# Layer norm of the convolution module: channel sums on GpSimd, one matrix product each for mean and variance

### What is the reference?

```python
def layernorm(x, g, b):
    xf = x.astype(jnp.float32)
    mu = jnp.mean(xf, axis=-1, keepdims=True)
    var = jnp.mean(jnp.square(xf - mu), axis=-1, keepdims=True)
    y = (xf - mu) * lax.rsqrt(var + EPS) * g.astype(jnp.float32) + b.astype(jnp.float32)
    return y.astype(x.dtype)

def conformer_conv(u, w_dw, b_dw, ln_g, ln_b):
    glu = u[..., :CONF_WIDTH] * jax.nn.sigmoid(u[..., CONF_WIDTH:])
    c = causal_dwconv(glu, w_dw) + b_dw.astype(glu.dtype)      # 31 taps
    c = layernorm(c, ln_g, ln_b)
    return jax.nn.silu(c)

    # in the layer
    x = x + (jnp.concatenate([y_dn, y_cf], axis=-1) @ w_out[l]).astype(x.dtype)
    h = rmsnorm(x, norm_ffn[l])
```

### Which lines change?

GpSimd adds blocks 0 and 1 to blocks 2 and 3 (128 x 512 elements out) and then the two halves (128 x 256), once for the convolution's output and once for its squares. The mean and the variance are then one product each in place of four accumulating ones. On TensorE the mean stands behind the first gated projection unit and the variance behind the second. On VectorE the subtraction of the mean stands behind part 0 of the convolution, and the multiplication by the reciprocal deviation behind part 1, right ahead of the first gating multiplication.

```diff
     csq = sb("conv_squares", [P, CB, G_TOK])
+    pair_sum = [sb(f"ln_pair_sum{k}", [P, 2, G_TOK]) for k in range(2)]
+    all_sum = [sb(f"ln_block_sum{k}", [P, G_TOK]) for k in range(2)]
...
+    c_added, sq_added = Signal(sem("p2_c_added"), 2), Signal(sem("p2_squares_added"), 2)
...
 
         def body(it):
             s = it.s
-            if it.out:
-                conv.after(eng, s - 1)
-                if it.steady or s >= 2:
-                    centred.after(eng, s - 2)
-                for b in range(CB):
-                    ins = eng.matmul(mean_v, mean_w[:, :], C[1 - it.p][:, b, :], start=(b == 0), stop=(b == CB - 1))
-                ins.then_inc(mean_full.sem, 1)
             if it.proj:
                 h_taken.after(eng, s + 1)
                 glu_unit(it, 0)
             if it.out:
-                c_sq.after(eng, s - 1)
+                c_added.after(eng, s - 1)
+                if it.steady or s >= 2:
+                    centred.after(eng, s - 2)
+                eng.matmul(mean_v, mean_w[:, :], all_sum[0][:, :], start=True, stop=True).then_inc(mean_full.sem, 1)
+            if it.proj:
+                glu_unit(it, 1)
+            if it.out:
+                sq_added.after(eng, s - 1)
                 if it.steady or s >= 2:
                     v_ln.after(eng, s - 2)
-                for b in range(CB):
-                    ins = eng.matmul(var_v, mean_w[:, :], csq[:, b, :], start=(b == 0), stop=(b == CB - 1))
-                ins.then_inc(var_full.sem, 1)
+                eng.matmul(var_v, mean_w[:, :], all_sum[1][:, :], start=True, stop=True).then_inc(var_full.sem, 1)
             if it.proj:
-                for b in range(1, 4):
+                for b in range(2, 4):
                     glu_unit(it, b)
 
             def out_tile(j):
...
                 for j in range(2):
                     eng.scalar_tensor_tensor(out=h2[:, j, :], in0=x2[it.p][:, j, :], scalar=x2rs[:, j:j + 1],
                                              in1=nf_bc[:, :], op0=ALU.mult, op1=ALU.mult).then_inc(h2_nrm.sem, 1)
+            if it.conv and it.proj:
+
+                glu.after(eng, s)
+                if it.steady or s >= 1:
+                    conv.after(eng, s - 1)
+                eng.tensor_copy(G[1 - it.p][:, :, 0:HIST], G[it.p][:, :, G_TOK:]).then_inc(hist.sem, 1)
+
+            ends = (4, 9, 17, 25, 30, 31) if not it.steady and s == 0 else (4, 8, 11, 13, 15, 19, 23, 28, 31)
+
+            def part(n):
+                if n < len(ends):
+                    t0 = ends[n - 1] if n else 0
+                    convolve(it, t0, ends[n] - t0)
+
+            part(0)
             if it.out:
                 mean_full.after(eng, s - 1)
                 c = C[1 - it.p]
                 eng.tensor_tensor(c[:, :, :], c[:, :, :], mid(mean_v, CB), ALU.subtract).then_inc(centred.sem, 1)
-            if it.conv and it.proj:
-
-                glu.after(eng, s)
-                if it.steady or s >= 1:
-                    conv.after(eng, s - 1)
-                eng.tensor_copy(G[1 - it.p][:, :, 0:HIST], G[it.p][:, :, G_TOK:]).then_inc(hist.sem, 1)
-
-            ends = (4, 9, 17, 25, 30, 31) if not it.steady and s == 0 else (4, 8, 11, 13, 15, 19, 23, 28, 31)
-
-            def part(n):
-                if n < len(ends):
-                    t0 = ends[n - 1] if n else 0
-                    convolve(it, t0, ends[n] - t0)
-
-            part(0)
+            part(1)
             if it.out:
                 v_rs.after(eng, s - 1)
                 c = C[1 - it.p]
                 centred.after(eng, s - 1)
                 eng.tensor_tensor(c[:, :, :], c[:, :, :], mid(vrs[:, :], CB), ALU.mult).then_inc(c_nrm.sem, 1)
-            part(1)
             glu_unit(it, 0)
             part(2)
             glu_unit(it, 1)
...
         eng.wait_ge(params_in, 16 * N_PARAMS)
         over_steps(eng, body)
 
+    def pool(eng):
+        def block_sum(g, k, src, made, full):
+            if g is not None:
+                full.after(eng, g)
+            eng.tensor_tensor(pair_sum[k][:, :, :], src[:, 0:2, :], src[:, 2:4, :], ALU.add).then_inc(made.sem, 1)
+
+        def total(g, k, made):
+            made.after(eng, g, 1)
+            eng.tensor_tensor(all_sum[k][:, :], pair_sum[k][:, 0, :], pair_sum[k][:, 1, :], ALU.add).then_inc(made.sem, 1)
+
+        def body(it):
+            s = it.s
+            if it.out:
+                before = s - 2 if it.steady or s >= 2 else None
+                conv.after(eng, s - 1)
+                block_sum(before, 0, C[1 - it.p], c_added, mean_full)
+                total(s - 1, 0, c_added)
+                c_sq.after(eng, s - 1)
+                block_sum(before, 1, csq, sq_added, var_full)
+                total(s - 1, 1, sq_added)
+
+        over_steps(eng, body)
+
     def started(name, program):
         def run(eng):
             for s in ahead[name]:
...
-    programs = dict(sync=sp, tensor=pe, scalar=act, vector=dve)
+    programs = dict(sync=sp, tensor=pe, scalar=act, vector=dve, gpsimd=pool)
...
             eng.wait_ge(env["consts_in"], 16)
             passes[0]["gpsimd"](eng)
             meet(eng, 1)
+            passes[1]["gpsimd"](eng)
             meet(eng, 2)
             passes[2]["gpsimd"](eng)
             meet(eng, 3)
```

More of the change, by code:

```diff
@@ L1068, in conformer_pass @@
         vector=[x_nrm, h2_nrm, centred, c_nrm, glu, conv, x2_sum, logit, hist],
-        gpsimd=[])
+        gpsimd=[c_added, sq_added])
     env["x2_out"], env["h2_out"], env["logit"] = x2_out, h2_out, logit
@@ L1359, in body @@
                                              in1=nf_bc[:, :], op0=ALU.mult, op1=ALU.mult).then_inc(h2_nrm.sem, 1)
[L1360 to L1363, removed]
             if it.conv and it.proj:
@@ L1379, in body @@
             if it.out:
+                mean_full.after(eng, s - 1)
+                c = C[1 - it.p]
+                eng.tensor_tensor(c[:, :, :], c[:, :, :], mid(mean_v, CB), ALU.subtract).then_inc(centred.sem, 1)
+            part(1)
+            if it.out:
                 v_rs.after(eng, s - 1)
```

### Where does the old version spend its time?

One profiled execution on the slowest core, in us unless ns is written; L12 is line 12 of the kernel. 1 busy time (PEld: TensorE's weight loads), 2 busy tenths in 40 slices (PEclk: granted clock), 3 DMA queues, 4 the chain that ended last, 5 costly groups with the idle time before them and its releaser, 6 DMA issues.

```text
span 2760.7 us, 32136 instructions
## 1 busy us (share of the span) xinstructions
PE 2537.8 (92%) x10966; PEld 1737.2 (63%) x10967; DVE 1312.2 (48%) x2713; ACT 687.5 (25%) x1211; POOL 416.9 (15%) x409
## 2 busy tenths in 40 slices
PE   7999999999999879999997709999999999999998
PEld 6889898989999768666764404444444444444443
DVE  3466565656656678998999221222222221221212
ACT  1231313223132322222221201222222222222222
POOL 0112211112211110000000051111111111111111
PEclk9999999999999989999998759999999999999999
DMA  4000000000000411111112266776656567779993
GB/s 172 16 2 23 24 1 24 1 24 24 1 24 1 145 34 39 69 69 69 69 54 78 96 185 226 266 264 255 249 213 243 205 246 277 272 266 343 346 336 143
DMA packets 90203, 372.17 MB, mean 135 GB/s; under 512 B 12016, under 2 KB 26352, under 8 KB 65520
## 3 DMA queue, kind: packets, MB, share of 16 engines
q1 hardware_dynamic: 60688, 273.14, 27.6%
q0 software_dynamic: 29408, 97.62, 9.5%
HBM read 299.39 MB, written 71.34 MB: 134 GB/s over the span
## 4 chain that ended last, share of the span: by engine, by line
PE 63%; DMA 15%; DVE 8%; issue 8%; ACT 3%; POOL 2%; POOLq 0%; SPq 0%; DVEq 0%; ACTq 0%
PE bank L394 10%; PE bank L1780 7%; PE bank L1761 6%; PE bank L1765 6%; PE bank L1142 6%; PE bank L1177 6%; DMA out<-normed_sums,entries_now 5%; DMA residual_rows<-x_rows,entries_now 4%; DVE conv_out L1333 3%; PE bank L492 3%; PE bank L512 2%; PE bank L516 2%; PE bank L407 2%; DMA expert_w<-in_w_down 2%; DMA expert_w<-in_w_gate 2%
## 5 line engine op out<-in xcount | busy, mean ns | idle before, releaser
L394 PE MATMUL bank<-hT,mixer_weights 128*128 128x256 f32 x1536 | 363.9, 383 | 0.0
L1761 PE MATMUL bank<-expert_w,gathered_T 128*128 128x512 f32 x736 | 334.0, 608 | 28.1 <-DMA expert_w<-in_w_down 26.7
L1780 PE MATMUL bank<-expert_w,hidden_T 128*128 128x512 f32 x736 | 328.1, 599 | 12.7 <-DVE hidden_T L1855 12.7
L1765 PE MATMUL bank<-expert_w,gathered_T 128*128 128x512 f32 x736 | 323.4, 592 | 0.0
L394 PEld LDWEIGHTS bank<-hT,mixer_weights 128*128 128x128 f32 x1536 | 279.9, 190 | 31.2
L1761 PEld LDWEIGHTS bank<-expert_w,gathered_T 128*128 128x128 f32 x736 | 141.4, 194 | 215.7 <-issue 215.7
L1765 PEld LDWEIGHTS bank<-expert_w,gathered_T 128*128 128x128 f32 x736 | 139.8, 190 | 176.0 <-issue 176.0
L1780 PEld LDWEIGHTS bank<-expert_w,hidden_T 128*128 128x128 f32 x736 | 136.0, 190 | 175.5 <-issue 154.0
L1864 DVE SCALAR_TENSOR_TENSOR sum_rows<-bank,entries_now,residual_rows 128x512 f32<-128x512 f32 x92 | 66.7, 749 | 289.2 <-DMA residual_rows<-x_rows,entries_now 190.9
L1142 PE MATMUL bank<-hT,mixer_weights 128*128 128x256 f32 x896 | 198.8, 383 | 0.8 <-ACT hT L1230 0.7
L1333 DVE SCALAR_TENSOR_TENSOR conv_out<-glu,dw_taps,conv_out 128x256 f32<-128x256 f32 x480 | 192.8, 486 | 0.0
(11 more groups left out here) (278 smaller groups left out, 3387.8 us busy)
## 6 DMA issues: line engine op xcount, KB each, us to landing
expert_w<-in_w_gate SPq DMA_DIRECT2D x64, 1024.0 KB, 7.5
expert_w<-in_w_up SPq DMA_DIRECT2D x64, 1024.0 KB, 7.6
expert_w<-in_w_down SPq DMA_DIRECT2D x64, 1024.0 KB, 7.7
x_group<-in_x SPq DMA_DIRECT2D x16, 1024.0 KB, 5.3
residual<-in_x SPq DMA_DIRECT2D x8, 1024.0 KB, 9.0
x_rows<-x_mixed SPq DMA_DIRECT2D x8, 1024.0 KB, 5.1
h_rows<-h_ffn SPq DMA_DIRECT2D x8, 1024.0 KB, 6.8
mixer_weights<-in_w_in SPq DMA_DIRECT2D x3, 2048.0 KB, 16.7
```

What stands on the lines that cost most here:

```text
L394: ins = eng.matmul(dst[:, (q // 2) * G_TOK:(q // 2 + 1) * G_TOK], w_sb[:, k, c * P:(c + 1) * P], hT[:, k, :], start=(k == 0), stop=(k == K ...
L1761: ins = eng.matmul(bG[:, :], xT[:, k, :], wg[half][:, k, :], start=(k == 0), stop=(k == KD - 1))
L1765: ins = eng.matmul(bU[:, :], xT[:, k, :], wu[half][:, k, :], start=(k == 0), stop=(k == KD - 1))
L1780: ins = eng.matmul(bY[n][:, :], haT[:, q, :], wd[half][:, q, n * HALF:(n + 1) * HALF], start=(q == 0), stop=(q == KE - 1))
```

### What were the times without the change?

| what | value |
|---|---|
| time, median of 3 | 2768.33 us (2761.18 to 2771.44) |
| the profiled execution's own time | 2762.37 us |
| span of its trace | 2760.7 us |
| convolution pass in the trace | begins at about 1025 us |
| TensorE busy, 1160 to 1210 us | 50.00 of 50.00 us, granted clock 1.00 |
| VectorE busy, 1160 to 1210 us | 45.75 of 50.00 us |
| VectorE, one step (h_ffn at 1189.54 to the end of the last x_mixed at 1250.70) | 61.2 us, of it 1.27 us idle |
| convolution instruction on VectorE (128 x 256) | 486 ns mean, 6.42 us for 16 in a row |
| sigmoid on ScalarE (128 x 256) | 384 ns mean |
| GpSimd busy, 1010 us to 1460 us | 0.00 us |

### Did it help?

Slower: a run takes 1.1% more time than it did.

With the change the kernel takes 2794.60 us (2788.50 to 2801.83, four runs) against 2764.76 us (2756.77 to 2771.44, four runs) for the kernel before beside it: 1.011 times as long, 95% interval 1.0066 to 1.0154. It is slower by about 30 us, inside the range forecast and slower as forecast.

The account below looks back on a forecast made before the run. VectorE, not TensorE, was to set the convolution pass's pace: 59.9 + 4.0 + 1.9 = 65.8 us a step, 67.5 with GpSimd's hold. Step-by-step differences came to +17 us, 2785 us, 8 times in 10 between 2770 and 2796.

Parts of the forecast that it names:

- TensorE's saving is real but does not set the pace: Convolution pass: shorter statistics save TensorE 2.65 us a step, 18.5 us over seven steps, but TensorE stops setting the pace.
- VectorE now waits 4.0 us for SiLU, table load and sigmoid, which part 1 of the convolution had hidden: Between the multiplication by the deviation and the first gating, VectorE stands idle 4.0 us a step for ScalarE.
- The 1.9 us for ScalarE's row norm at the step's end come into the open, so that VectorE's cycle without GpSimd is 65.8 us: At the step's end VectorE needs ScalarE's 1.9 us row norm, formerly mostly hidden: 59.9 + 4.0 + 1.9 = 65.8 us.
- GpSimd's sums hold VectorE 1.7 us a step: In part 1 of the convolution, GpSimd's sums of the squares slow VectorE by 1.7 us, making a step 67.5 us.
- The loop's jump hides part of it: In the convolution pass, the loop's jump and the step at a lower clock hide part of VectorE's longer cycle.
- The sums of the output are free: GpSimd's sums of the convolution's output fall into the step's end, where VectorE idles; no cost was counted.
- +5.5 us ahead of the first regular step, +2 us behind the last: First and last terms of the step-by-step forecast: +5.5 us, and +2 us where the last step's sums form a serial chain.
- the forecast step total of +9.9 us: Regular steps between the two ends, forecast against the trace as +3.8, +0.2, +3.5, +0.1, +1.5 and +0.8 us.

### Why was the prediction right in its direction and range, and where a step missed?

The main cause of the slowdown: GpSimd's sum of the squares is shut out by VectorE. VectorE issues 16 convolution instructions, both of whose inputs lie in SBUF, without a gap, and GpSimd's addition of 128 x 512 elements, 1.27 us when VectorE leaves it alone, lasted 6.29 us in six of the eight cases. The variance then comes late for two engines: TensorE stands still up to 9.7 us for the sum, and VectorE waits up to 4.2 us for the deviation. The chain that ended last ran from the logits over h_ffn, the squares, the held sum and the rest of TensorE's list to the next logits, 69.1 us. With the variance alone put back as four products on TensorE, VectorE's wait vanished, a middle step (from one h_ffn to the next on VectorE) fell from 70.2 to 65.9 us, the pass took 544.3 us as in the kernel before and not 569.3 us, and the kernel took 2764.56 us, 1.0014 times the kernel before (0.9985 to 1.0042), against 1.011 for the change. That the two SBUF inputs are what matters was not tried by itself. It is read from the same sum on the convolution's output: at 1200.17 us it ran for 0.5 us beside a VectorE instruction that reads PSUM, and took 1.26 us.

Point by point:

- *TensorE's saving is real but does not set the pace.* Right. Two instructions stand for eight for each statistic, and TensorE has less to do; but the kernel with the variance back on TensorE, whose mean is still one product, only ties with the kernel before.
- *VectorE now waits 4.0 us for SiLU, table load and sigmoid, which part 1 of the convolution had hidden.* Right in size: 4.01, 3.95, 4.01, 3.95 and 3.86 us in five steps. As a cost it did not count in the changed kernel: with the convolution's part 2 ahead of the first gating it was gone, but VectorE then waited about 4.7 us for the logits, the steps with the sum held took 68.4 to 75.2 us (67.2 to 74.4 with the change alone), and the kernel took 2783.86 us (ratio 1.0097, 1.0060 to 1.0135). It counts once the variance is back on TensorE: there the same move took the pass from 544.3 to 534.8 us.
- *The 1.9 us for ScalarE's row norm at the step's end come into the open, so that VectorE's cycle without GpSimd is 65.8 us.* Right as a sum: with both statistics on TensorE in the new order the steps took 65.9 us and the kernel 2765.44 us. In the changed kernel itself the row norm is mostly hidden again, because the steps are longer and TensorE's logits come later than it.
- *GpSimd's sums hold VectorE 1.7 us a step.* This step failed. It was drawn from the DeltaNet pass, where GpSimd was at work first and a VectorE instruction took 1.49 instead of 0.48 us. In the changed kernel VectorE's run of 16 is already going when the squares are ready, and in six of seven cases GpSimd waited for the whole run. Only the first time, at 1076.28 us, did it go as forecast: the sum took 1.54 us and VectorE's 16 instructions 7.91 instead of 6.42 us. In the six others the price was 3.9 to 4.2 us of waiting for the deviation, and TensorE's list came late besides: 70.2 us for a middle step, where 67.5 was forecast. With part 1 of the convolution twice as long the sum took 12.62 us in four steps. With part 1 moved behind the multiplication by the deviation, so that nothing ran beside the sum, it took 1.26 to 1.28 us in all eight and the kernel 2773.11 us, some 18 us less than with the change.
- *The loop's jump hides part of it.* Right in kind: the step with the jump grew by 2.6 us, its neighbours by 6.5 and 6.2.
- *The sums of the output are free.* Right: 1.27 us each, and a kernel without them took the same steps.
- *+5.5 us ahead of the first regular step, +2 us behind the last.* Both missed: +1.5 and -2.8 us. In the last step, where TensorE had stood idle, the shorter product counts after all: the variance took 3.78 us for eight instructions before (1.73 us in a middle step) and 1.22 us for two after, and the first half of the output projection 16.97 and 15.44 us.

So the forecast step total of +9.9 us was in the trace +26.2, and the two ends gave back 8.8 us of what was forecast for them: 17 us in all against 24.9 us in the pass and 29.8 us in the medians. The range held because the first miss was partly covered by the second, and that is in part luck: 2794.60 us lies 1.4 us inside its end of 2796 us, and the measured difference of 29.8 us is more than the 27.7 us by which that end lies above the 2768.33 us from which it was reckoned. The kernel before came out at 2764.76 us with the fourth run. The 5 us by which the medians differ more than the pass are not explained; the kernels scatter by more than that.

The Trainium skill says in "SBUF — State Buffer", under "Who interferes with whom", that a VectorE instruction with two SBUF inputs contends with a GpSimd instruction that reads SBUF, and that one with at most one SBUF input (outside the modes that use both ports) does not. Under "SBUF: two separate sides" it says that whichever of the two starts first has the shared ports for its whole instruction while the other blocks. The trace agrees that it is all or nothing, and a sum beside a VectorE instruction with a PSUM input was not held. Where GpSimd got in early, six times of 21 in the three runs with work over the sum, the length fits too: 1.54 us are the rest of the VectorE instruction then under way and the sum's own 1.27 us. In the 15 others it does not fit. By that rule GpSimd would have got in after one VectorE instruction, at most 0.5 us, and it waited through the rest of a run of 16, or of 32, although the next VectorE instruction is recorded as starting 0.33 us behind the sum. The measurement decides for the length of the wait. Whether the ports were ever free within the run the trace does not show: its instructions last 0.48 us and start every 0.40 us, so each is recorded as begun before the one ahead has ended.

### What carries over to other kernels?

Work laid over a wait helps only if it does not stop the engine that is waited for. Before moving an addition to GpSimd, look at what VectorE does at that moment: next to an unbroken run of two-input SBUF instructions the addition can last as long as the run. The work then hides next to nothing of the wait (4.18 us left with 6.33 us of work laid over it, 4.98 us with none) and does more over another wait, here the sigmoid's 4.0 us. And before taking a wait out, see whether the chain that ended last runs over it: the sigmoid's wait could go and the step stayed near 69 us. Last, when an engine close behind the busiest one gets a new wait, the saving on the busiest is worth only the gap between the two; here 65.6 us against 65.8 us left nothing.

### What did the runs show of the hardware that was not expected?

- Contention between VectorE and GpSimd was not symmetric. With GpSimd's seven sums in a row in the DeltaNet pass, single VectorE instructions waited about 1 us. With VectorE's instructions in a row, one GpSimd instruction lasted 6.29 us (16 instructions) or 12.62 us (32) instead of 1.27 us.
- Now and then GpSimd gets in all the same: once of seven times in the changed kernel, twice of seven with the first gating behind part 2 of the convolution, three of seven with part 1 twice as long. The starts tell nothing, about 1.25 us behind the run's start in either case. What decides it stays open.
- The wait of 6.2 us at the loop's jump on VectorE, which the profile puts down to issue, is absent where VectorE does not wait for the logits ahead of it. With the variance on TensorE the same place showed 1.94 us, put down to the row norm. Why was not tried.
- TensorE's clock was lower behind its new idle time. From 1140 to 1205 us its granted clock was 1.00 before, 2.4 GHz throughout; after the change it was 0.92 on average, so for part of that stretch at 1.2 GHz, behind a stop of 9.66 us for GpSimd's sum. (From 1210 to 1275 us it was 0.97 in both.) In the kernel before 96 projection instructions in a row took 20.72 us, so 64 would take 13.8 us. Behind that stop 64 took 16.08 us, 2.3 us more (chain of waits of the kernel after):

```profile
1150.62 1.22 PE bank L1165 x2
1151.84 16.08 PE bank L1145 x64
```
